# First expert table's products: tokens streamed from last to first, PSUM columns written from last to first

### What does this kernel compute?

```python
def peer_ffn(x, w_query, sub_keys, u_table, v_table):
    ...
    e_idx = jnp.take_along_axis(cand_idx, top_pos, axis=-1)
    gates = jax.nn.softmax(top_s, axis=-1)
    ...
    def one_chunk(args):
        x_c, idx_c, g_c = args
        u = u_table[idx_c]
        hid = jax.nn.gelu(jnp.einsum('cd,ced->ce', x_c, u), approximate=False)
        return jnp.einsum('ce,ced->cd', g_c * hid, v_table[idx_c])
```

### Which lines change?

In `hidden`, both moving operands are read along the tokens with a step of -1, from column 255 to column 0, and the PSUM destination is written with a step of -1 too. Token t still lands in PSUM column t. The stationary operands, the number and order of the matmuls, the buffers and all waits stay.

```diff
             def hidden(q):
-                three(hid_bank(q), [((t_hi[:, q, P * c:P * (c + 1)], t_lo[:, q, P * c:P * (c + 1)]),
-                                               (xt_hi[:, c, :], xt_lo2[:, c, :])) for c in range(DC)]
+                three(hid_bank(q)[:, ::-1], [((t_hi[:, q, P * c:P * (c + 1)], t_lo[:, q, P * c:P * (c + 1)]),
+                                              (xt_hi[:, c, ::-1], xt_lo2[:, c, ::-1])) for c in range(DC)]
                       ).then_inc(hid_done, 1)
```

### What did one profiled run look like?

How to read it: one execution, slowest core, us unless ns; L and a number is a source line. 1 busy time by engine, 2 the same in 40 slices (tenths; PEclk the granted TensorE clock), 3 DMA queues, 4 the chain that set the end, 5 groups by cost and what they waited for, 6 DMA issues and landing times.

```text
span 954.3 us, 19175 instructions
## 1 busy us (share of the span) xinstructions
PE 946.7 (99%) x6220; PEld 863.2 (90%) x6220; DVE 689.4 (72%) x1389; ACT 614.5 (64%) x1039; POOL 334.2 (35%) x148
## 2 busy tenths in 40 slices
PE   9999999999999999999999999999999999999998
PEld 6988889999999999999999998888888888888887
DVE  6648864999987888889888875555555555566763
ACT  6778754456676888888888875544545554556643
POOL 0003500288887777777777772000000000000000
PEclk9999999999999999999999999999999999999999
DMA  9860453055555544444444445555567776655521
GB/s 335 305 257 1 156 214 133 24 177 185 189 180 175 175 161 170 163 167 158 172 160 170 164 167 196 185 193 197 197 229 236 239 244 222 195 197 191 188 105 45
DMA packets 46459, 172.08 MB, mean 180 GB/s; under 512 B 5043, under 2 KB 8668, under 8 KB 44892
## 3 DMA queue, kind: packets, MB, share of 16 engines
q1 hardware_dynamic: 46284, 171.53, 51.9%
q10 hardware_dynamic: 144, 0.15, 0.1%
HBM read 169.55 MB, written 2.11 MB: 180 GB/s over the span
## 4 chain that ended last, share of the span: by engine, by line
PE 88%; ACT 4%; DVE 3%; issue 2%; DMA 2%; POOL 1%; SPq 1%; DVEq 0%; ACTq 0%; POOLq 0%
PE bank L1262 12%; PE bank L1261 12%; PE bank L1263 12%; PE pair L1597 12%; PE pair L1600 12%; PE pair L1599 12%; PE pair L1558 3%; DMA h<-x 1%; PE pair L1295 1%; PE pair L1296 1%; PE pair L1297 1%; PE bank L1295 1%; PE bank L1297 1%; PE bank L1296 1%; PE bank L1642 1%
## 5 line engine op out<-in xcount | busy, mean ns | idle before, releaser
L613 ACT ACTIVATE t_hi<-t_raw 128x1024 fp32r<-128x1024 f32 x256 | 270.3, 1056 | 165.9 <-DMA t_raw<-v_chunks 162.5
L1233 POOL TENSOR_TENSOR t_lo<-t_raw,t_hi 128x1024 fp32r<-128x1024 f32 x130 | 311.9, 2411 | 147.0 <-ACT t_hi L613 147.0
L1262 PE MATMUL bank<-xt_lo,t_hi 128*128 128x256 f32 x1024 | 287.5, 281 | 0.0
L1261 PE MATMUL bank<-xt_hi,t_hi 128*128 128x256 f32 x1024 | 287.0, 280 | 0.2 <-POOL t_lo L1233 0.2
L1263 PE MATMUL bank<-xt_hi,t_lo 128*128 128x256 f32 x1024 | 286.5, 280 | 0.0
L964 DVE TENSOR_TENSOR t_lo<-t_raw,t_hi 128x1024 fp32r<-128x1024 f32 x126 | 154.4, 1226 | 136.5 <-ACT t_hi L613 136.3
L1597 PE MATMUL pair<-t_hi,g_hi 128*128 128x512 f32 x512 | 199.5, 390 | 0.3 <-DVE g_lo L1144 0.3
L1599 PE MATMUL pair<-t_lo,g_hi 128*128 128x512 f32 x512 | 199.2, 389 | 0.0
L1600 PE MATMUL pair<-t_hi,g_lo 128*128 128x512 f32 x512 | 199.2, 389 | 0.0
L1263 PEld LDWEIGHTS bank<-xt_hi,t_lo 128*128 128x128 f32 x1024 | 193.1, 189 | 0.0
L1261 PEld LDWEIGHTS bank<-xt_hi,t_hi 128*128 128x128 f32 x1024 | 192.8, 188 | 0.4 <-POOL t_lo L1233 0.4
(11 more groups left out here) (285 smaller groups left out, 1286.5 us busy)
## 6 DMA issues: line engine op xcount, KB each, us to landing
t_raw<-u_chunks SPq DMA_DIRECT2D x128, 512.0 KB, 3.2
t_raw<-v_chunks SPq DMA_DIRECT2D x128, 512.0 KB, 3.3
w_raw<-w_query SPq DMA_DIRECT2D x4, 2048.0 KB, 8.1
w_raw<-w_in SPq DMA_DIRECT2D x3, 2048.0 KB, 10.4
w_raw<-w_out SPq DMA_DIRECT2D x2, 2048.0 KB, 8.2
wg_raw<-w_gate SPq DMA_DIRECT2D x8, 512.0 KB, 5.2
first_raw<-first SPq DMA_DIRECT2D x7, 384.0 KB, 7.0
w_raw<-w_in SPq DMA_DIRECT2D x4, 512.0 KB, 11.2
```

What stands on the lines that cost most here:

```text
L613: nc.scalar.activation(t_hi[:, q % RING, :], t_raw[:, q % RING, :], ACT.Copy).then_inc(t_hi_ready, 1)
L1233: nc.gpsimd.tensor_tensor(t_lo[:, q, :], t_raw[:, q, :], t_hi[:, q, :].bitcast(f32), ALU.subtract).then_inc(t_lo_pool, 1)
L1261: mm(dst, ah, bh, start=(c == 0), stop=False)
L1262: mm(dst, ah, bl, start=False, stop=False)
```

### How fast was the old version?

| | before |
|---|---|
| median of 3 runs | 954.15 us (953.89 to 954.45) |
| span of the profiled execution | 954.3 us |
| TensorE busy (PE) | 946.7 us, 99%, 6220 matmuls |
| VectorE busy (DVE) | 689.4 us, 72% |
| ScalarE busy (ACT) | 614.5 us, 64% |
| GpSimd busy (POOL) | 334.2 us, 35% |
| chain that ended last | PE 88%, of it 36% of the span in `three` (L1261, L1262, L1263) |
| granted TensorE clock | 9 or more tenths of full speed in every slice |

### Faster or slower?

New time over old: 1.0028, so close to no change.

| | before | after |
|---|---|---|
| median, 5 runs each | 954.45 us (953.89 to 955.15) | 957.74 us (955.49 to 959.98) |
| ratio, 95% interval | | 1.0028 (1.0017 to 1.0038) |
| span of the profiled execution | 954.3 us | 953.7 us |

The changed kernel is slower: by 3.3 us between the medians, and by 0.28% by the ratio, which is estimated from all runs and is not the ratio of the two medians (1.0034). Its runs are also spread wider, 4.5 us against 1.3, and the profiled execution was the fastest of the five (955.49 us). The profiled execution of the kernel before was a long one: a launch's time is 1.7 to 1.8 us above its span in every run that has both, so a span of 954.3 us stands for about 956.0 us (an estimate), more than any of its five timed runs. So the two spans must not be read as the result.

The account below looks back on a forecast made before the run. The prediction took TensorE to bound the kernel, with 117 ns between starts of 3,072 matmuls; the reversal added 0 x 3,072 = 0, so it forecast 954.2 us, range 938 to 975.

Parts of the forecast that it names:

- the likeliest case: In the 3,072 matmuls of `hidden`, the reversal costs nothing: time stays at 954 us; chance of within 0.2%: 0.48.
- The failed step: In `hidden`, read and write ports take a step of -1 as they take +1: 0 x 3,072 = 0.
- The mechanism that was named but not chosen: Moving stream of `hidden` meets weight load or another engine's access: gain at most 31 us; partial 3 to 9, either sign.
- The strongest way to the other side: In `hidden`, descending fp32 streams go one element at a time, not in pairs: 338 us more, about 1,292 us.

### Why was the prediction right about the range and wrong about the likeliest case?

The main cause of the measured outcome: reading the moving operands from the last token to the first raised the mean distance between the starts of TensorE's matmuls in the stage of table `u`. That stage went from 392.4 us to 393.8 us in one traced execution and to 396.8 us in another; divided by its 3,328 matmuls (3,072 of `hidden` and 256 of the gates) this is 117.9, 118.3 and 119.2 ns. TensorE is idle for 0.2 us or less before these matmuls, so nothing absorbs the growth: 954.45 us became 957.74, and in a second set of runs 954.67 became 958.29. The spans of the traced executions also hold up to 1.4 us of difference in the lead-in and 0.9 us in the stage of table `v`, so they show the growth less exactly than the stage does.

- **What bounds the stage.** The prediction read that TensorE bounds it, with 0.2 us of idle time before 3,072 matmuls and the clock at its 2.4 GHz level, and that the distance between starts is what counts. This held: after the change the granted clock was 1.00 and the idle time 0.1 us, and the stage grew by the distance alone.
- **The failed step.** The prediction put the cost of a step of -1 at nothing: "If the read and write ports take a step of -1 as they take +1, the sum is 0 x 3,072 = 0, and the time stays at 954." It gave no row for this, only the argument that neighbours stay neighbours. It was right for the writes and wrong for the reads. With only the PSUM writes reversed the kernel took 955.06 us, ratio 1.0005 (0.9996 to 1.0014), and the stage 392.6 us. With only the reads reversed it took 956.31 us, ratio 1.0022 (1.0012 to 1.0033), and its three matmul groups had the mean durations of the changed kernel's first trace. The term of 0 ns should have been +0.4 ns by one trace of the changed kernel and +1.4 ns by the other (1.3 and 4.3 us over 3,072).
- **The mechanism that was named but not chosen.** The prediction said that a part of each matmul's time, 7 to 10 ns, may come from the moving stream meeting the weight load or another engine's access at particular addresses, and that a change of 1 to 3 ns is worth 3 to 9 us of either sign. A few ns per matmul do hang on where the operands lie. With the low half of x placed 128 bytes lower and everything read forwards, the distances from the 5th to the 95th percentile were all 120 ns and the kernel took 963.92 us, ratio 1.0094 (1.0080 to 1.0108). With the same placement and the reads reversed it took 958.23 us. So reversal costs 3.3 to 3.6 us at the kernel's own placement and saves 5.7 us at the other. A descending read is therefore not dear in itself: what it costs depends on the placement, and the kernel before stood at the best of the four combinations measured. That the reversal acts by changing how the streams' addresses follow each other fits this and was not shown. At the lower placement reads and writes were turned together; that the writes cost nothing was measured at the kernel's own placement alone.

| length of the stage of table u, traced executions | forward reads | reversed reads |
|---|---|---|
| low half of x (xt_lo2) 128 bytes up, as in the kernel before | 392.4 us | 393.8 and 396.8 us |
| xt_lo2 128 bytes lower | 400.4 us | 395.2 us |

- **The strongest way to the other side.** The prediction priced a descending stream fetched or written one element at a time at 338 us more. It did not come: the mean distance between matmuls of 256 columns stayed within 1.4 ns of what it had been.
- **The range.** 938 to 975 us held the time, but it reaches about 2% to either side, and the measured change is 0.28% (0.17 to 0.38%). So it says little for the mechanism. The likeliest case, within 0.2% of before (0.48), did not come; slower by over 0.2% (0.30) did. A time well below 954 us would have needed the address effect to save time; no variant here was faster than the kernel before.
- **The size seen in one trace.** The first trace of the changed kernel shows 1.3 us, the median 3.3. The traced execution was the fastest of its five. A second trace, of an execution at 958.02 us, shows 4.3 us more than before in the same stage. The two agree, at 118.9 ns between matmuls against 117.8 before, until TensorE breaks off after 36 of the table's 128 chunks for six transposes; from chunk 40 on one runs at 117.65 ns and the other at 118.95, against 117.5 before, to the end of the stage.

The Trainium skill, in "PSUM — Partial Sum Buffer", section "Specifications (TRN2)", says that PSUM has 8-byte cachelines and that any non-contiguous access pattern slows matmuls significantly. A step of -1 over 256 fp32 columns does not count as such here: with the writes alone reversed the stage took 392.6 us against 392.4.

The Trainium skill, in "TensorE: Matmul & The Clock Gate", section "Step-by-step: what each phase is for", says that the moving operand and the weights have read ports of their own, so that a weight load takes no read bandwidth from the running matmul. No run here separates the two streams. What the runs do show is that 128 bytes in the place of one moving operand, everything read forwards, are worth 8.0 us of this stage (392.4 against 400.4 us), 2.4 ns for each of its 3,328 matmuls.

What stays open: which accesses meet, those of one moving stream and the next, of a moving stream and the weights, or of TensorE and other engines; and why the stream takes one distance or the other behind an interruption. How often each comes is not known either, since only two executions of the changed kernel were traced. Two of its ten timed runs lie below 956.5 us, as the traced short one does; with the reads alone reversed it was seven of ten, and whether the direction of the writes has a part in that is open. One other placement was measured, and for one operand only. Reversing the order of the stationary columns was not tried.

### What carries over to other kernels?

Where TensorE is the bound and hardly waits, the start-to-start distance times the count is the stage, and 0.4 ns is visible: read it from start stamps over the whole stage, since the busy time of a stretch and the clock do not show it. Look at the placement of an operand tile (here an offset of 128 bytes) and the direction of its read together, and measure the combinations: here the direction cost time at one placement and saved time at the other. Look at the spread of the runs before trusting one trace, because the traced execution can be the best of them.

### What did the runs show of the hardware that was not expected?

- Shifting one moving operand by 128 bytes lengthened a stage of 3,328 matmuls from 392.4 us to 400.4 us. The distances between its 256-column fp32r matmuls went from a varied pattern (112 to 121 ns) to a flat 120 ns.
- One program with reversed reads ran the same 3,328 matmuls in 393.8 us or in 396.8 us. The two executions agreed to 0.1 ns in the mean until six transposes broke the stream, and from chunk 40 on they had a mean of 117.65 or 118.95 ns for some 280 us, at the same granted clock of 1.00.
- A PSUM destination written from the last column to the first cost nothing measurable with forward reads (ratio 1.0005, interval 0.9996 to 1.0014).
